# Memory norm and first key copies moved into the second and third gated tile of a two-layer encoder step

**Profile.** How to read it: one execution, slowest core, us unless ns; L and a number is a source line. 1 busy time by engine, 2 the same in 40 slices (tenths; PEclk the granted TensorE clock), 3 DMA queues, 4 the chain that set the end, 5 groups by cost and what they waited for, 6 DMA issues and landing times.

```text
span 662.6 us, 9552 instructions; the slowest of 8 cores (660.8 to 662.6 us)
## 1 busy us (share of the span) xinstructions
PE 623.5 (94%) x2896; PEld 510.5 (77%) x2896; DVE 516.8 (78%) x475; ACT 475.4 (72%) x519; POOL 18.6 (3%) x42
## 2 busy tenths in 40 slices
PE   1939999999999999999999899999999999999996
PEld 1728888887787887888888688888778788788874
DVE  2648887888988378978798787887898837898885
ACT  3687677787877368767777877777887736877774
POOL 0100000010100010000000000000010000000000
PEclk9988999999999999999999899999999999999998
DMA  8999999999999659999999999999999976999990
GB/s 227 336 336 342 329 328 343 340 318 343 330 327 348 249 180 319 329 351 340 342 336 333 321 332 340 334 339 346 334 332 324 333 267 173 330 338 347 343 339 29
DMA packets 30144, 207.50 MB, mean 313 GB/s; under 512 B 3754, under 2 KB 3754, under 8 KB 5776
## 3 DMA queue, kind: packets, MB, share of 16 engines
q1 hardware_dynamic: 27760, 199.11, 88.8%
q0 software_dynamic: 2192, 7.72, 3.9%
q10 hardware_dynamic: 144, 0.06, 0.0%
HBM read 205.75 MB, written 1.12 MB: 312 GB/s over the span
## 4 chain that ended last, share of the span: by engine, by line
PE 75%; DMA 9%; ACT 7%; issue 4%; DVE 3%; SPq 1%; ACTq 0%; DVEq 0%
PE psum L832 23%; PE psum L835 22%; PE psum L841 22%; DMA raw<-in_weights 9%; PE psum L849 3%; ACT w_hi L485 2%; PE psum L1002 2%; PE psum L989 2%; ACT w_hi L480 1%; DVE w_lo L671 1%; SPq L403 1%; ACT L554 1%; ACT gate L554 1%; DVE u_rows L746 0%; DVE hidden L729 0%
## 5 line engine op out<-in xcount | busy, mean ns | idle before, releaser
L671 DVE TENSOR_TENSOR w_lo<-raw,w_hi 128x2048 fp32r<-128x2048 f32 x172 | 389.4, 2284 | 13.8 <-ACT w_hi L485 13.6
L485 ACT ACTIVATE w_hi<-raw 128x2048 fp32r<-128x2048 f32 x172 | 328.2, 1916 | 60.8 <-PE psum L841 30.9
L832 PE MATMUL psum<-w_hi,x_hi 128*128 128x512 f32 x448 | 181.4, 405 | 3.1 <-ACT w_hi L485 2.1
L835 PE MATMUL psum<-w_hi,x_lo 128*128 128x512 f32 x448 | 176.6, 394 | 0.0
L841 PE MATMUL psum<-w_lo,x_hi 128*128 128x512 f32 x448 | 121.4, 393 | 0.6 <-DVE w_lo L671 0.6
L832 PEld LDWEIGHTS psum<-w_hi,x_hi 128*128 128x128 f32 x448 | 84.8, 189 | 23.6 <-issue 7.2
L841 PEld LDWEIGHTS psum<-w_lo,x_hi 128*128 128x128 f32 x448 | 85.0, 190 | 19.5 <-issue 1.4
L835 PEld LDWEIGHTS psum<-w_hi,x_lo 128*128 128x128 f32 x448 | 85.2, 190 | 16.1
L832 PE MATMUL psum<-w_hi,y_hi 128*128 128x512 f32 x240 | 94.4, 393 | 0.0
L835 PE MATMUL psum<-w_hi,y_lo 128*128 128x512 f32 x240 | 93.5, 390 | 0.0
L841 PE MATMUL psum<-w_lo,y_hi 128*128 128x512 f32 x240 | 74.0, 389 | 0.0
(11 more groups left out here) (106 smaller groups left out, 401.9 us busy)
## 6 DMA issues: line engine op xcount, KB each, us to landing
raw<-in_weights SPq DMA_DIRECT2D x188, 1024.0 KB, 10.2
cache_t<-in_cache_k_t POOLq DMA_DIRECT2D x2, 1024.0 KB, 11.5
rows_in<-in_cache_v POOLq DMA_DIRECT2D x2, 1024.0 KB, 14.5
rows_in<-in_mem_t SPq DMA_DIRECT2D x2, 512.0 KB, 9.6
cache_t<-in_mem POOLq DMA_DIRECT2D x1, 1024.0 KB, 18.1
pool_w<-in_pool_w POOLq DMA_DIRECT2D x2, 256.0 KB, 8.0
keys_t<-in_x_t SPq DMA_DIRECT2D x1, 448.0 KB, 14.1
x<-in_x POOLq DMA_DIRECT2D x1, 448.0 KB, 10.5
```

The source lines that it names most:

```text
L485: last = act.activation(w_hi[:, i % N_SPLIT, :], raw[:, i % N_RAW, :], ACT.Copy)
L671: last = dve.tensor_tensor(w_lo[:, i % N_SPLIT, :], raw[:, i % N_RAW, :], w_hi[:, i % N_SPLIT, :].bitcast(f32), ALU.subtract)
L832: pe.matmul(out, a_hi, hi[:, cols], start=first, stop=False)
L835: pe.matmul(out, a_lo, hi[:, cols], start=False, stop=False)
```

**Timings so far.**

- time, median of 3 runs: 666.13 us (665.05 to 666.72)
- profiled execution: 664.26 us, span 662.6 us
- spans of the 8 cores: 660.8 to 662.6 us
- TensorE busy: 623.5 us, 94% of the span
- VectorE busy: 516.8 us, 78%
- ScalarE busy: 475.4 us, 72%
- weights' queue: 88.8% of the 16 DMA engines' span
- memory traffic: 312 GB/s over the span

**Task.**

```python
def rms_norm(x, g):
    y = x * lax.rsqrt(jnp.mean(x * x, axis=-1, keepdims=True) + EPS)
    return y * g

def swiglu_ffn(h, w_in, w_out):          # D_MODEL 1024, D_FF 2816
    g, u = jnp.split(h @ w_in, 2, axis=-1)
    return (jax.nn.silu(g) * u) @ w_out

def mem_kv(mem, g, w_kv):                # mem: 256 rows of 1024
    k, v = jnp.split(rms_norm(mem, g) @ w_kv, 2, axis=-1)
    return k, v

def layer(x, l, ...):                    # DEPTH = 2
    x = x + 0.5 * swiglu_ffn(rms_norm(x, ffn_norm[l, 0]), ffn_w_in[l, 0], ffn_w_out[l, 0])
    x = x + token_mix(rms_norm(x, mix_norm[l]), ...)
    x = x + cross_attend(rms_norm(x, xattn_norm[l]), *mem_kv(mem, mem_norm[l], xattn_wkv[l]), ...)
    x = x + 0.5 * swiglu_ffn(rms_norm(x, ffn_norm[l, 1]), ffn_w_in[l, 1], ffn_w_out[l, 1])
```

**Modification.** The norm of x moves one step ahead, before the first `in` unit. The norm of the memory and the two key copies leave the head of the first layer and become steps beside the second and the third gated tile; the key transposes that read these copies move from the second and third tile to the fifth and sixth. The memory's rows (1 MB), which only its norm reads, are fetched once the first tile's group of products is done, and the identity matrix is fetched ahead of them.

```diff
     else:
+        yield "x_norm",
         yield "in", f, 0, 0
-        yield "x_norm",
         yield "in", f, 1, 0
-        yield "mem_norm",
-        yield from kv_copies(0, 0)
         yield "in", f, 0, 1
         yield "in", f, 1, 1
...
         if l == 0:
-            beside = {2: [("turn_k", 0, 0, 0)], 3: [("turn_k", 0, 0, 1)], 4: kv_steps(0, 2), 7: kv_steps(0, 3),
+            beside = {2: [("mem_norm",)], 3: kv_copies(0, 0), 4: kv_steps(0, 2), 5: [("turn_k", 0, 0, 0)],
+                      6: [("turn_k", 0, 0, 1)], 7: kv_steps(0, 3),
                       8: [("turn_k", 0, 1, 0)], 9: [("turn_k", 0, 1, 1)]}
...
             pool.wait_ge(mem_split, 2)
             pool.dma_start(x[0:R, :], d["x"]).then_inc(x_loaded, 16)
+            pool.dma_start(ident, d["mats"][:, MAT_ID:MAT_ID + P]).then_inc(ident_loaded, 16)
+            pool.wait_ge(group_done, group_value("in", 0, 0))
             pool.dma_start(mem_rows, d["mem"].rearrange("(i p) e -> p i e", p=P)).then_inc(mem_rows_loaded, 16)
-            pool.dma_start(ident, d["mats"][:, MAT_ID:MAT_ID + P]).then_inc(ident_loaded, 16)
```

**Forecast.** The prediction took ScalarE's order of work ahead of the first gate as the bound: 3.7 us won, 6.8 if the rows come behind, less 1 us charged to TensorE, net 3 to 5; 662.3 us, range 659.3 to 665.8.

**After the run.** Run time stayed within half a per cent, down by 0.25%.

The changed kernel took 664.64 us (median) against 666.33 us for the kernel before on the same chip: a ratio of 0.9975, 95% interval 0.9966 to 0.9984, which is 1.7 us less.

A forecast was written before the change was run, and what follows sets the result against it.

The forecast's parts named there:

- What bounds the kernel at the change is ScalarE's order of work: Ahead of the first gate: TensorE stood 8.6 us before the first transpose of hidden; the change takes 4.3 us out.
- 3.7 us at the first gate, 6.8 if the rows come behind: First tile: transpose near 45.2 instead of 48.9 us, 3.7 us won; 6.8 if the memory's rows come behind the last unit.
- ScalarE idles there, so I charge TensorE 1 us: Second and third tile: the memory's norm, 4.3 us, and two table loads, 2.6 us, cost TensorE only 1 us.
- strongest way to the other side: Second tile: a 6.9 us burst delays splits and next gate, TensorE stops over 5 us, clock falls: 667.5 us; slower 0.07.
- Later weights bear the shift: The DMA wait at 143.18 us was for a unit rounded three ahead of use; DMA share 0.49 in 230 to 245 us.
- What was won by then is kept to the end: After 230 to 245 us, where the DMA share is 0.49: the lead won by then stays to the end.

**Why the prediction was wrong in size.**

The direction was right and the size was not: 3.8 us were forecast and 1.7 measured. Even the 1.7 us flatter the mechanism: of the lead that it forecast, 0.5 us were left at 247 us, and the rest came in behind that, by a cause that the forecast did not name. In what follows a unit is 1 MB of weights that ScalarE rounds, a gate is the Silu of a gated tile, and the transposes of `hidden` are what TensorE does with a tile once its gate is done. Tiles are numbered from 0, so the third gate is that of tile 2.

**Main cause.** The change took the memory's norm out of a place where ScalarE held up the first gate and put it where it holds up the third. There it costs more: two table loads of 1.28 us that the head did not need. And the units just ahead of it did not land sooner, so it could start only at 53.1 us on the mean. On the mean over the cores the first gate came at 41.4 us instead of 47.0, 5.6 us ahead, and the third at 60.6 instead of 59.7, 0.9 us behind. TensorE, which in the kernel before does not wait for that gate, was 5.6 us ahead at the transposes of tile 0, 5.4 in tile 1, 2.9 in tile 2 and 1.4 in tile 3. With the norm and the fetch of its rows left out, its lead was 6.7 us in tile 3 and 4.4 at 247 us, and the kernel took 6.7 us less than before (ratio 0.9899). With the rows fetched early in both kernels, the norm in tile 2 instead of at the head brought the first gate 2.5 us forward (43.6 against 46.1 us) and the transposes of tile 3 0.7 us back (72.8 against 72.1). With the norm at the head, the rows early, and only the key copies, the key transposes and the norm of x moved, the kernel was as fast as the changed one (ratio 0.9975 each).

**"What bounds the kernel at the change is ScalarE's order of work": right.** TensorE's wait before the first transpose fell from between 8.6 and 9.6 us over the cores to between 3.4 and 5.3 us.

**"3.7 us at the first gate, 6.8 if the rows come behind": between the two.** The rows' fetch was issued only at 36.0 us on the slowest core and took 15.1 us to land, so it slowed the last unit ahead of the gate little, and the first gate won 5.6 us. This term was too small and should have made the time lower than forecast. Of it, 2.2 us were due to the late fetch, and of these about 0.5 lasted: with the rows fetched early the first gate came at 43.6 us, the norm of the memory began 0.6 us later, and at 247 us the kernel was level with the one before (247.6 us) where the changed one had 247.1. The times of the two do not tell them apart (ratio 0.9968 with the rows early, interval 0.9954 to 0.9981).

**"ScalarE idles there, so I charge TensorE 1 us": the step that failed.** ScalarE's idle time in the kernel before is summed over the stretch; the norm came as one block between the copy of the second tile's `hidden` and the third gate. On core 2: norm from 54.86, table load at 57.32, a unit at 59.15, table load at 61.08, gate at 62.38. TensorE waited 2.2 us there on all eight cores. On four it then waited 1.45 us for the next split of `hidden`. On the four others the clock fell. Core 0 of the changed kernel, of the first kind:

```profile
60.00:65.00 5.00, 3.36 (x14) 2.30 (x14) 4.92 (x4) 5.00 (x6) 0.00 (x0) 1.00 1.02 344
65.00:70.00 5.00, 4.49 (x20) 3.76 (x21) 4.58 (x6) 5.00 (x7) 0.00 (x0) 1.00 0.99 356
```

and core 2, of the second:

```profile
60.00:65.00 5.00, 2.78 (x12) 2.03 (x11) 1.97 (x2) 4.97 (x5) 0.00 (x0) 0.85 1.01 356
65.00:70.00 5.00, 4.86 (x18) 3.65 (x17) 5.00 (x4) 5.00 (x8) 0.00 (x0) 0.81 0.94 301
```

The drop cost nothing beside that wait. These lines of TensorE are the transposes of tile 2 and the first product with the split of `hidden` behind them, on core 0:

```profile
60.71 0.38 PE L849 MATMUL psum<-mats,hidden 112*128 112x112 f32 x2 [2.24 <-DVE hidden L729]
65.52 0.47 PE L832 MATMUL psum<-w_hi,y_hi 128*128 128x512 f32 x1 [1.45 <-DVE y_lo L676]
```

and on core 2:

```profile
63.66 0.60 PE L849 MATMUL psum<-mats,hidden 112*128 112x112 f32 x2 [2.22 <-DVE hidden L729]
68.47 0.47 PE L832 MATMUL psum<-w_hi,y_hi 128*128 128x512 f32 x1
```

They are 4.81 us apart on both, and 4.8 on all eight cores, against 3.4 in the kernel before. A mean granted clock of 0.83 over 10 us is 1.7 us of work lost at full speed, but it was lost while TensorE would have waited. So the charge was 2.24 and 1.4 us, some 3.7 in all, not 1. The forecast's strongest way to the other side (the burst delays the next gate, TensorE stops there for over 5 us and its clock falls again, 667.5 us) had this mechanism, at more than twice the wait. With the two table loads left out the wait for `hidden` and the drop of the clock vanished, a wait of 1.0 to 1.3 us for the split stayed, the third gate came 3.5 us earlier and the kernel was 1.3 us faster than the changed one. The Trainium skill ("ScalarE: Activation LUTs", What ACT_TABLE_LOAD costs) puts a switch of table sets at 1283 ns for the load and about 1380 ns of drain. The trace agrees with the first number (1.28 us) and shows no such drain: the unit ahead of the load ended at 41.36 us, the load began at 41.38 and the gate at 42.67.

**"Later weights bear the shift": failed close by.** The forecast looked at one wait for weights at 143 us and not at the units just behind the first gate. There the DMA engines were busy all the time in the kernel before too (share 0.97 in 40 to 50 us), so a ScalarE that runs ahead meets units that have not landed: its idle time for weights in 38 to 150 us rose from 0.3 to 5.8 us. TensorE hardly waited for them itself (its lead fell from 5.6 to 5.4 us up to the transposes of tile 1); they set when the norm of the memory could start. Without the 1 MB of the memory's rows the idle time was 1.3 us, the norm started 2.9 us earlier, and the kernel was 2.7 us faster than the changed one. With the table loads left out the idle time was 23.2 us, and of 3.5 us won at the third gate 1.3 came out.

**"What was won by then is kept to the end": right up to 247 us.** Between the copies of x at about 153 us and those at 247 us lay 93.9 us in the kernel before and in the changed one alike, and the 0.5 us of lead at 153 us were the 0.5 us at 247 us. Behind that the difference did not stay but grew, to 1.5 us in the mean span.

**The norm of x.** It filled a wait for weights, as forecast, but moved alone it gave nothing (ratio 1.0002): the next unit waited 1.65 us for its own transfer.

**What stays open.** At 247 us only 0.5 us were won; the mean span is 1.5 us shorter. The rest of the difference arose later, in code that the change does not touch. In 360 to 380 us, around a wait of 2.1 us for `hidden`, the granted clock was 0.91 on all eight cores before and on five of the changed kernel, and 1.00 on three. From 247 us to the end those three took 412.2 to 413.2 us, the others 412.7 to 414.5, and the kernel before 413.5 to 414.8. The other kernels show the same link: over all 62 core timelines behind the means given here, the 16 with a clock of 1.00 in 360 to 380 us took 412.7 us on the mean from 247 us to the end, the 46 with 0.91 took 414.2. How many cores of eight kept the clock went from none (before) and one (norm of x moved alone; norm back at the head) to five (rows fetched early). That is one profiled execution of each, and no run tested what decides it or whether the change causes it. So a difference of about 1 us between the times of two of these kernels does not by itself show what the first 75 us won or lost; the moments up to 247 us do.

**What to carry to other kernels.**

When work is moved off the critical chain of an engine, place it by the wait that it will stand in front of, not by the engine's idle time summed over the stretch, and count the table loads that its new neighbours make necessary. When the DMA engines are busy all the time, a lead that is won early can be used only up to what has landed. A transfer moved behind the point that one watches comes back at the next units. Compare kernels by moments of the engine that bounds them (here TensorE's transposes, tile by tile) to see where a lead is lost: the gate of another engine can come late without holding anything up, and two equal times can hide different leads.

**What the runs showed of the hardware.**

A wait of about 2.2 us of TensorE in tile 2 was followed by a drop of its granted clock on four cores of eight and by none on the other four, in the same execution (0.83 against 1.00 in 60 to 70 us). Later, around a wait of 2.1 us at 360 to 380 us, the clock was 0.91 on 46 and 1.00 on 16 of 62 cores. Waits of about 0.95 us in tile 2, with the rows fetched early, were followed by no drop on any core. At the lower level matmuls of 512 columns started 0.43 us apart, at the upper 0.23 us; the Trainium skill ("TensorE: Matmul & The Clock Gate", Wait — 56ns, not 53.3ns?) gives 426.7 and 215.7 ns, and the trace agrees with the first and is a little above the second.

The fetch of 1 MB on GpSimd's queue took 15.1 us from issue to landing while the weights' queue was full, and ScalarE's waits for weights of 2.79 and 2.44 us at 48.46 and 52.81 us fall into and just behind that time.
